# Eight-core hybrid decoder layer: the w_in transfers released by the landing of token block 0 instead of block 1

## The chip, the cores and the metric

The kernel runs on the 8 cores of one Trainium2 chip, each core with the same program and its own eighth of the batch. The metric is the device time in microseconds (us) of the slowest core. The profile shows one further execution, in which every core has a span (its first to its last instruction).

## What is computed

One layer of a hybrid decoder over a prompt (8 sequences of 2048 tokens, one a core) and 128 single-token samples (16 a core), width 1024. Cut to what matters here:

```python
xn = _rmsnorm(x, norm1_g)                       # x * rsqrt(mean(x*x) + EPS) * g
z = jnp.einsum('btd,de->bte', xn, w_in)         # 1024 -> 1792: x branch, gate, q, k, v
xr, gr, q, k, v = jnp.split(z, IN_SPLITS, axis=-1)
xc, new_conv = _causal_conv(xr, conv_buf, conv_w, conv_b)
hs, h_last = _rglru(xc, h0, ...)                # per-token linear scan
rec = (hs * jax.nn.gelu(gr)).astype(x.dtype)
att = _prompt_attention(q, k, v, attn_sinks)    # window of 128, learned sinks
mix = jnp.concatenate([_rmsnorm(rec, g1), _rmsnorm(att, g2)], axis=-1)
h = x + jnp.einsum('bte,ed->btd', mix, w_out)
y = h + swiglu_ffn(_rmsnorm(h, norm2_g))        # then a final RMSNorm
```

## The kernel before

A core works its 2048 tokens in four stages of 512 tokens, and each stage in four token blocks of 128 (index `s`, 0 to 3). Weights arrive in float32 and are held in bf16. The projection weight `w_in` is cut into 14 chunks of 128 columns, each [128 x 1024], written to the tile `WIN`; GpSimd issues their transfers, since they convert the type on the way (queue q0, software_dynamic, in the profile). SyncE issues the plain transfers (queue q1, hardware_dynamic). Both queues run on the same 16 DMA engines.

The order on every engine is written out by hand: a timetable of slots per stage is walked by each engine's program, and an engine executes its instructions in that order. Stage -1 (the start) projects the first 512 tokens, mixes them and leads into the feed-forward network, from which on TensorE has nearly gapless work.

The start runs like this:

- SyncE issues the identity, the small table `COLS`, the four token blocks of the first stage (`RES` <- `xp`, L1691, 512 KB each, semaphores l_res0 to l_res3), then the samples (`XSMP`, L1692). It then waits for the ninth `w_in` chunk (L1693) before it issues small sample states and the first three rows of `w_out` (L1584, into space of `RES`).
- GpSimd writes some constants (L1558 to L1565), waits at L1566, and then issues 17 transfers in one go: 14 chunks of `w_in` (L1568) in the order `WIN_ORDER`, with the two gate matrices `BDA` and `BDX` (L1570, L1571) and the attention mask (L1573) in between. Only behind these stand its first pieces of arithmetic: for each token block an addition and scaling (L1473) and a power (L1476), which turn the sum of squares into 1/rms.
- ScalarE squares and sums each token block (L1015) as it lands.
- VectorE multiplies the block by 1/rms (`XN`, L1223), waits for TensorE's transposes (L686), and evacuates them with the gain (`XT`, L1208). All four blocks must be there before the projection.
- TensorE first runs matmuls whose results nobody reads (`warm`, L895, two each, ten of these pairs). They wait for the first chunk of `w_in`. Five pairs stand ahead of the first transposes, four between the blocks' transposes. Then follow the transposes and the projection: L696 chunk by chunk, L710 for v.
- Later in the start VectorE scales rows of `w_out` (L1230) ahead of the first row maxima of attention (L1300).

```python
        def warm(_, n):
            pe.wait_ge(*after(f"l_win{WIN_ORDER[0]}"))
            ps = take(("warm", n), "warm", n)
            for _ in range(2):
                ins = e.matmul(ps[:, :], WIN[:, WIN_ORDER[0], 0, :], WIN[:, WIN_ORDER[0], 0:4, :], start=True, stop=True)
```

In `after("l_res1", 0)` the digit in the name is the token block and the second argument the stage.

Of the kernel before, what the change touches and what calls it, by code (L numbers as in the profile page):

```python
# [41 lines left out]
class Tally:  # L42
# [18 lines left out]
    def done(self, name, *key, by=1):  # L61
        s = SEM_OF.get(name, name)
        self.count[s] = self.count.get(s, 0) + by
        self.value[(name, key)] = s, self.count[s]
        self.step[(name, key)] = self.now
        return self.sem(s), by
# [4 lines left out]
    def after(self, name, *key):  # L71
        assert (name, key) in self.value or self.first, (name, key)
        s, value = self.value.get((name, key), (SEM_OF.get(name, name), 1))
        assert self.step.get((name, key), self.now) <= self.now, (name, key, self.step[(name, key)], self.now)
        return self.sem(s), value
# [350 lines left out]
def emit(nc, T, places):  # L426
    done, landed, after, latest = T.done, T.landed, T.after, T.latest
# [1039 lines left out]
    def pool_program(e):  # L1467
        T.now = (-2, 0)
        pool = Waits(e)
# [93 lines left out]
        e.memset(KT[:, 0:128], 0.0).then_inc(*done("kvinit"))  # L1563
        e.memset(VTOK[:, 7, :, 0:64], 0.0).then_inc(*done("kvinit"))
        e.memset(VTOK[:, :, :, 64:65], 1.0).then_inc(*done("kvinit"))  # L1565
        pool.wait_ge(*after("l_res1", 0))  # L1566
        for n, ch in enumerate(WIN_ORDER):
            e.dma_start(out=WIN[:, ch, :, :].rearrange("p k j -> p (k j)"), in_=win_d[ch]).then_inc(*landed(f"l_win{ch}"))  # L1568
            if n == 3:
# [137 lines left out]
    with nc.Block() as block:  # L1707
        block.tensor(pe_program)
        block.scalar(act_program)
        block.vector(dve_program)  # L1710
        block.gpsimd(pool_program)
        block.sync(sp_program)
# [112 lines left out]
```

## Time and profile before

| | us |
|---|---|
| median of 3 runs | 772.19 (771.18 to 772.98) |
| the profiled execution | 771.46 |
| its spans, cores 0 to 7 | 768.0, 766.9, 769.9, 767.3, 768.1, 769.4, 769.1, 768.0 |
| TensorE busy on core 2 | 720.1 (94% of the span) |
| ScalarE busy on core 2 | 342.0 (44%) |
| GpSimd busy on core 2 | 198.8 (26%) |

Core 2 is the slowest of the execution. Between its span of 769.9 us and the time of 771.46 us lie 1.56 us that no engine's instruction covers. GpSimd's issues of transfers take its time but aren't counted as busy in the page; in the timeline they stand with their duration. A share of the DMA engines over 1 means that transfers overlapped in the records.

### The profile page before, as it was taken

To read this page: it belongs to the slowest core of one execution; us is meant where nothing else is said; L and a number is where in the kernel's file an instruction comes from. 1 tells how busy PE (TensorE), PEld (TensorE's weight loads), DVE (VectorE), ACT (ScalarE), POOL (GpSimd) and SP (SyncE) were. 2 spreads that over 40 slices of the span, in tenths; PEclk is the share of its full clock that TensorE was granted. 3 is DMA by queue.
4 is the path that set the end of the run, shared out by engine and by line. 5 is a ranking of instruction groups with operands and counts; after the bars stand their busy time and mean duration, and the time that the engine had idled before them with its cause. 6 is when DMAs were issued, how large, how long until landed. Compare 5 with 4: busy or idle time off the path is not lost.

```text
span 769.9 us, 14798 instructions; the slowest of 8 cores (766.9 to 769.9 us)
## 1 busy us (share of the span) xinstructions
PE 720.1 (94%) x4644; PEld 355.3 (46%) x4644; DVE 447.5 (58%) x886; ACT 342.0 (44%) x642; POOL 198.8 (26%) x383
## 2 busy tenths in 40 slices
PE   1886699999989999999999999999999999999995
PEld 0433455545444545444555555544444444444442
DVE  0658874576577564666477563486575655523335
ACT  3198843765554342483744441457732423100102
POOL 4213732252534242223162230113130012000001
PEclk9998999999999999999999999999999999999999
DMA  7972546879998986598678585378964666845542
GB/s 162 161 257 58 137 108 142 155 143 195 203 209 148 208 163 127 131 227 230 163 160 220 129 187 151 100 212 231 178 204 111 154 141 173 261 130 171 152 131 114
DMA packets 74027, 127.75 MB, mean 166 GB/s; under 512 B 20336, under 2 KB 23824, under 8 KB 73792
## 3 DMA queue, kind: packets, MB, share of 16 engines
q1 hardware_dynamic: 56816, 97.12, 42.8%
q0 software_dynamic: 17136, 29.70, 26.5%
q8 instruction: 39, 0.64, 0.3%
q14 instruction: 36, 0.29, 0.1%
HBM read 127.35 MB, written 28.12 MB: 202 GB/s over the span
## 4 chain that ended last, share of the span: by engine, by line
PE 82%; DVE 6%; issue 4%; ACT 4%; POOL 3%; DMA 1%; DVEq 0%; SPq 0%; POOLq 0%; ACTq 0%
PE FB L842 36%; PE FB L871 18%; PE MB L696 8%; PE MB L811 6%; PE FB L860 1%; PE MB L686 1%; PE FB L696 1%; PE MB L822 1%; PE MB L774 1%; DMA RES<-xp 1%; ACT P L1095 1%; POOL WIN L1568 1%; PE MB L768 1%; PE MB L710 1%; PE MB L782 1%
## 5 line engine op out<-in xcount | busy, mean ns | idle before, releaser
L842 PE MATMUL FB<-XT,WF 128*128 128x512 bf16 x1408 | 320.1, 379 | 0.5 <-DVE RES L1360 0.4
L842 PEld LDWEIGHTS FB<-XT,WF 128*128 128x128 bf16 x1408 | 134.5, 98 | 158.1 <-issue 5.3
L871 PE MATMUL FB<-WF,FFT 128*128 128x512 bf16 x660 | 152.5, 380 | 0.1
L1127 ACT ACTIVATE TH<-FB 128x512 f32<-128x512 f32 x88 | 52.6, 598 | 172.5 <-PE FB L842 171.9
L1351 DVE SCALAR_TENSOR_TENSOR TH<-TH,FB 128x512 f32<-128x512 f32 x88 | 60.3, 685 | 98.7 <-PE FB L842 91.8
L1544 POOL DMA_DIRECT2D WF<-w_ffn x102 | 58.4, 573 | 179.5 <-PE FB L842 54.5
L871 PEld LDWEIGHTS FB<-WF,FFT 128*128 128x128 bf16 x660 | 61.9, 98 | 71.9 <-issue 4.3
L696 PE MATMUL MB<-XT,WIN 128*128 128x512 bf16 x336 | 78.6, 379 | 0.0
L1473 POOL TENSOR_SCALAR SM<-SM 128x1 f32<-128x1 f32 (+1 forms) x68 | 17.7, 261 | 230.1 <-ACT JUNK L1015 212.6
L1360 DVE TENSOR_TENSOR RES<-FB,RES 128x512 f32<-128x512 f32 x64 | 42.4, 690 | 50.7 <-PE FB L871 46.1
L1353 DVE SCALAR_TENSOR_TENSOR FFT<-FB,TH 128x512 bf16<-128x512 f32 x88 | 60.9, 692 | 9.4
L1015 ACT ACTIVATE JUNK<-RES 128x1024 bf16<-128x1024 f32 x36 | 37.9, 1054 | 57.5 <-DVE RES L1360 28.4
L1095 ACT ACTIVATE P<-MB,SM 128x256 bf16<-128x256 f32 (+1 forms) x114 | 44.1, 470 | 23.2 <-DVE SM L1296 23.0
L1296 DVE CUSTOM_DVE_ANT_0 MB<-MB,MASK,NSINK 128x256 f32<-128x256 f32 x96 | 40.8, 486 | 15.2 <-PE MB L768 15.2
L696 PEld LDWEIGHTS MB<-XT,WIN 128*128 128x128 bf16 x336 | 32.0, 98 | 36.3 <-issue 0.2
L1476 POOL TENSOR_TENSOR SM<-SM,PW 128x1 f32<-128x1 f32 (+1 forms) x68 | 43.0, 633 | 10.1
L1342 DVE SCALAR_TENSOR_TENSOR RES<-MB,SM,RES 128x512 f32<-128x512 f32 x27 | 20.0, 748 | 23.9 <-PE MB L811 23.9
L1524 POOL TENSOR_TENSOR SM<-SM,COLS 128x4 f32<-128x4 f32 x32 | 10.3, 321 | 90.3 <-DVE SM L1296 69.2
L1266 DVE SCALAR_TENSOR_TENSOR XC<-XR,COLS,XC 128x512 f32<-128x512 f32 x36 | 27.1, 751 | 4.7 <-DVE XC L1266 0.9
L811 PE MATMUL MB<-WOUT,ATT 128*128 128x512 bf16 x108 | 27.8, 380 | 0.0
L1226 DVE SCALAR_TENSOR_TENSOR XN<-RES,SM,GB 128x1024 bf16<-128x1024 f32 x16 | 20.5, 1281 | 10.7 <-PE MB L686 5.9
L811 PE MATMUL MB<-WOUT,REC 128*128 128x512 bf16 x96 | 24.6, 379 | 0.0
(278 smaller groups left out, 838.2 us busy)
## 6 DMA issues: line engine op xcount, KB each, us to landing
WF<-wf_scr SPq DMA_DIRECT2D x162, 256.0 KB, 3.1
WF<-w_ffn POOLq DMA_DIRECT2D x94, 256.0 KB, 6.0
wf_scr<-WF SPq DMA_DIRECT2D x64, 256.0 KB, 6.8
RES<-xp SPq DMA_DIRECT2D x16, 512.0 KB, 7.5
y_p<-RES SPq DMA_DIRECT2D x16, 512.0 KB, 6.6
XSTG<-xp SPq DMA_DIRECT2D x9, 512.0 KB, 6.7
RES<-w_out SPq DMA_DIRECT2D x8, 512.0 KB, 6.3
WIN<-w_in POOLq DMA_DIRECT2D x14, 256.0 KB, 14.6
```

Source lines behind the costliest of these rows:

```text
L696: ins = e.matmul(ps[:, :], WIN[:, ch, c, :], XT1[key[1] % 2][:, c, :], start=(c == 0), stop=(c == 7))
L811: ins = e.matmul(ps[:, :], x, WOUT[:, c, dh * 512:(dh + 1) * 512], start=(c == 0), stop=(c == 7))
L842: ins = e.matmul(FB[ib][:, :], w, XT2[:, c, :], start=(c == 0), stop=(c == 7))
L871: ins = e.matmul(FB[s][:, :], FFT[:, fl * 512 + s * 128:fl * 512 + (s + 1) * 128], w, start=(fl == 0), stop=(fl == HF - 1))
L1095: e.activation(P[m % 2][:, hc * 256 + no_prev(u, m // 2):(hc + 1) * 256], MB.of(("sc", u, m, hc // 2))[:, (hc % 2) * 256 + no_prev(u, m // ...
L1127: e.activation(TH[:, f % 2, :], FB[2 * fl % 4][:, :], AF.Tanh, scale=0.5).then_inc(*done("th", t, f))
L1296: e.tensor_tensor_reduce(sc, sc, MASK[:, :], scale=-1.0, scalar=NSINK[:, 4 * cp + hc:4 * cp + hc + 1], op0=ALU.add, op1=ALU.min, accum_out ...
L1351: e.scalar_tensor_tensor(TH[:, f % 2, :], TH[:, f % 2, :], 1.0, FB[(2 * fl + 1) % 4][:, :], ALU.add, ALU.mult).then_inc(*done("thu", t, f))
L1353: e.scalar_tensor_tensor(FFT[:, fl * 512:(fl + 1) * 512], FB[2 * fl % 4][:, :], 0.5, TH[:, f % 2, :], ALU.mult, ALU.mult).then_inc(*done(" ...
L1360: e.tensor_tensor(x, FB[s][:, :], x, ALU.add).then_inc(*done("add", t, h, dh, s))
L1476: e.tensor_tensor(dst, src, col if n == 1 else col.broadcast_to([src.shape[0], n]), ALU.pow).then_inc(*done(names[1], *key))
L1544: e.dma_start(out=WF[:, n % NW, 0:width(n)], in_=wf_d[n % UNITS, :, 0:width(n)]).then_inc(*landed(*unit_landed(n)))
```

## The change

One semaphore name. GpSimd's wait ahead of its 17 transfers is for the landing of token block 0 instead of token block 1.

```diff
         e.memset(VTOK[:, :, :, 64:65], 1.0).then_inc(*done("kvinit"))
-        pool.wait_ge(*after("l_res1", 0))
+        pool.wait_ge(*after("l_res0", 0))
         for n, ch in enumerate(WIN_ORDER):
             e.dma_start(out=WIN[:, ch, :, :].rearrange("p k j -> p (k j)"), in_=win_d[ch]).then_inc(*landed(f"l_win{ch}"))
```

No instruction moves on any engine. On GpSimd, where the wait stands, the difference of the two orders is one row (in brackets the semaphore that it waits for):

```order
@@ -12,5 +12,5 @@
 L1564 MEMSET VTOK 128x2x64
 L1565 MEMSET VTOK 128x16
-L1568 DMA WIN<-w_in 128x1024 [waits s_l_res1]
+L1568 DMA WIN<-w_in 128x1024 [waits s_l_res0]
 L1568 DMA WIN<-w_in 128x1024 x3
 L1570 DMA BDA<-bd 128x512
```

The constants ahead of the wait and the transfers behind it stay as they were; only the event that lets the first of them go is another.

## Rows read from the trace of the kernel before

**Rows 1.** Page: chain that ended last, shares of the span by engine.

```profile
PE 82%; DVE 6%; issue 4%; ACT 4%; POOL 3%; DMA 1%; DVEq 0%; SPq 0%; POOLq 0%; ACTq 0%
```

**Rows 2.** Chain of waits, core 2, first 30 us: start, duration, what.

```profile
2.44 7.62 DMA RES<-xp
...
10.67 0.78 POOL WIN L1568
...
19.97 0.20 POOL SM L1473
```

**Rows 3.** Timeline, core 2: start, duration, engine, line, operation, [idle before, releaser].

```profile
10.67 2.38 POOL L1568 DMA_DIRECT2D WIN<-w_in  x4 [8.84 <-DMA RES<-xp]
...
23.49 0.19 POOL L1473 TENSOR_SCALAR SM<-SM 128x1 f32<-128x1 f32 x1
```

**Rows 4.** Core 2, the first RES transfer alone: issue duration, start, time to landing.

```profile
L1691 SPq DMA_DIRECT2D RES<-xp x1: 432/432/432, 2.0 to 2.0; - x1
...
DMA to landing us min/median/max: 5.2/5.2/5.2
```

**Rows 5.** Timeline, ScalarE on core 2, the squares of blocks 1 and 3.

```profile
10.20 1.06 ACT L1015 ACTIVATE JUNK<-RES 128x1024 bf16<-128x1024 f32 x1 [1.54 <-DMA RES<-xp]
...
12.79 1.06 ACT L1015 ACTIVATE JUNK<-RES 128x1024 bf16<-128x1024 f32 x1 [0.20 <-DMA RES<-xp]
```

**Rows 6.** Timeline, TensorE on core 2, warm matmuls, transposes, projection.

```profile
17.30 3.57 PE L895 MATMUL MB<-WIN 128*128 128x512 bf16 x8 [17.30 <-DMA WIN<-w_in]
20.67 1.06 PE L895 MATMUL FB<-WIN 128*128 128x512 bf16 x2
21.99 0.72 PE L686 MATMUL FB<-IDB,XN 128*128 128x128 bf16 x8 [0.26 <-DVE XN L1223]
...
29.30 3.61 PE L696 MATMUL FB<-XT,WIN 128*128 128x512 bf16 x16 [1.82 <-DVE XT L1208]
```

**Rows 7.** Core 2, the first WIN transfer alone: issue duration, start, time to landing.

```profile
L1568 POOL DMA_DIRECT2D WIN<-w_in x1: 775/775/775, 10.7 to 10.7; - x1
...
DMA to landing us min/median/max: 6.5/6.5/6.5
```

**Rows 8.** Stretches, core 2: five engines' busy time, granted clock, DMA share, GB/s.

```profile
11.50:12.00 0.50, 0.00 (x0) 0.00 (x0) 0.00 (x0) 0.50 (x1) 0.50 (x2) 1.00 0.40 156
...
12.50:13.00 0.50, 0.00 (x0) 0.00 (x0) 0.00 (x0) 0.30 (x3) 0.50 (x2) 1.00 0.00 0
13.00:13.50 0.50, 0.00 (x0) 0.00 (x0) 0.00 (x0) 0.50 (x1) 0.50 (x2) 1.00 0.60 25
```

**Rows 9.** Timeline, core 5: ScalarE's first square, GpSimd's first issue, transposes, projection.

```profile
6.66 1.06 ACT L1015 ACTIVATE JUNK<-RES 128x1024 bf16<-128x1024 f32 x1 [0.70 <-DMA RES<-xp]
...
9.44 0.78 POOL L1568 DMA_DIRECT2D WIN<-w_in  x1 [7.61 <-DMA RES<-xp]
...
20.77 0.61 PE L686 MATMUL FB<-IDB,XN 128*128 128x128 bf16 x8 [2.27 <-DVE XN L1223]
...
28.09 2.10 PE L696 MATMUL FB<-XT,WIN 128*128 128x512 bf16 x9 [1.30 <-DVE XT L1208]
```

**Rows 10.** Timeline, core 2, VectorE's first w_out row and first row maxima.

```profile
42.95 0.76 DVE L1230 TENSOR_SCALAR WOUT<-RES,COLS 128x1024 bf16<-128x1024 f32 x1 [4.00 <-DMA RES<-w_out]
...
44.74 0.76 DVE L1300 TENSOR_REDUCE SM<-MB 128x2 f32<-128x256 f32 x2 [1.03 <-PE MB L768]
```

**Rows 11.** Timeline, TensorE, first feed-forward matmuls on core 2.

```profile
122.90 1.89 PE L842 MATMUL FB<-XT,WF 128*128 128x512 bf16 x8
```

**Rows 12.** The same on core 5.

```profile
122.06 1.89 PE L842 MATMUL FB<-XT,WF 128*128 128x512 bf16 x8
```

**Rows 13.** Timeline, TensorE on core 3 ahead of its projection.

```profile
22.78 1.06 PE L895 MATMUL FB<-WIN 128*128 128x512 bf16 x2
...
27.02 0.60 PE L895 MATMUL FB<-WIN 128*128 128x512 bf16 x2
28.15 2.10 PE L696 MATMUL FB<-XT,WIN 128*128 128x512 bf16 x9 [0.54 <-DVE XT L1208]
```

## The prediction

> **What bounds the kernel now.** I read the shares of the chain first: TensorE holds 82% of it and GpSimd only 3% [rows 1]. So the middle of the kernel is matmul work that this edit doesn't touch; what it can move is the head, and a head that moves carries everything behind it along, as long as no other wait takes over. Then the chain in order of time shows who holds the head: the transfer of token block 1 until 10.06 us (2.44 + 7.62), GpSimd's first w_in issue at 10.67, and at 19.97 GpSimd's first piece of the norm [rows 2]. Between these two stand the 17 issues and nothing else: 19.97 - 10.67 = 9.30 us. The norm's inputs had long been there: the square of block 1 began at 10.20, that of block 3 at 12.79 [rows 5]. So the norm is late only because GpSimd's queue is in order and the issues stand ahead of it; they stand late because of the wait, in which GpSimd sat idle for 8.84 us [rows 3]. Behind it, VectorE and TensorE follow step by step until the projection begins at 29.30, where TensorE had waited 1.82 us for XT [rows 6]. From the first issue to the projection it is 29.30 - 10.67 = 18.63 us on core 2, and 28.09 - 9.44 = 18.65 us on core 5 [rows 3, 6, 9]: on a core whose first issue came 1.23 us earlier, the projection came 1.21 us earlier. That is the experiment of this change, made by chance between two cores.
>
> **What the edit removes.** Block 0 was issued at 1.97 and took 5.2 us, so it landed at 7.2 [rows 4]; block 1 landed at 10.06. GpSimd's issue followed the landing by 10.67 - 10.06 = 0.61 us [rows 2]. With the new wait it begins at 7.2 + 0.6 = 7.8 us on core 2, which is 2.9 us earlier. On core 5, ScalarE's first square began on block 0's landing at 6.66 [rows 9]; on core 2 the square that block 1 released began at 10.20, and GpSimd 0.47 us behind it [rows 3, 5]. So core 5's issue would begin at 6.66 + 0.47 = 7.1, 2.3 us earlier. The 17 issues cost what they cost, 9.30 us; none is added.
>
> **What it adds: two queues at once.** The first w_in packets appeared on the DMA engines at about 13.0, 2.3 us after the first issue, and between 12.5 and 13.0 the engines moved nothing; they moved 156 GB/s in the half microsecond from 11.5 [rows 8]. With the issue at 7.8 the first packets come at 10.1, while blocks 2 and 3 still travel. Three things could suffer.
>
> Block 3's norm: it landed by 12.79 [rows 5] and GpSimd asks for it at 23.49 [rows 3], so at 23.49 - 2.9 = 20.6 then. Its square takes 1.06 us plus a read of some 0.2; it may land as late as 19.3. Nearly 7 us of cover: cost nothing. Blocks 1 and 2 have landed or nearly so when the packets come.
>
> The warm matmuls: this one has a price. The first w_in chunk landed 6.5 us after its issue [rows 7], TensorE's ten warm matmuls began at 17.30, the last two at 20.67 and 21.1, and the first transposes at 21.99 had waited only 0.26 us for XN [rows 6]. So on core 2 the warm matmuls are as late as the norm within 0.26 us. If the chunk still takes 6.5 us from its issue, TensorE keeps pace. If it doesn't, everything beyond 0.26 us is lost. Bounds: below, nothing (the engines were idle and slow to start when it travelled before: 25 GB/s at 13.0 to 13.5 [rows 8], and that start would now pass beside block 3's data); above, 2.4 us, the whole time from 10.1 to 12.5 in which the blocks' data hold the engines, less 0.26. I take 0.5 on core 2: nearer to the lower end, because the engines' idle stretch is what the stream would fill and because core 5 shows 2.27 us of idle time ahead of the same transposes [rows 9], with a chunk as soon there. On core 5 the loss is nothing up to that 2.27.
>
> The later weights: once the w_in stream runs, it and w_out fill the engines until w_out's first row lands at 42.95 and VectorE goes on. The stream moves forward only by what idle time it fills, some 1.7 us by the shares below 1 between 11.5 and 14.5 (the first and last of these stretches: [rows 8]), not by 2.9. The first row maxima behind that row had 1.03 us of waiting for TensorE of their own [rows 10]: of the 1.2 us by which w_out falls behind, 1.0 is covered and 0.2 remains, on VectorE, in a stretch where the chain runs through ScalarE. I cost it at nothing, and 0.2 at the outside. The samples' block (L1692) is used far later.
>
> The Trainium skill's page "DMA: Bandwidth & Descriptors", section "Queues, rings and completion order", says that a DMA engine takes turns between the queues that have work, packet by packet. By that rule the blocks' rest and the first chunks share the engines from 10.1 and the first chunk comes late; this speaks against the edit and is the first rival's mechanism. Ahead of 13 us core 2 has only one of the two queues loaded, so these rows neither bear it out nor speak against it.
>
> **How much of it arrives at the end.** Core 2 began its projection 1.21 us behind core 5 and its feed-forward network 122.90 - 122.06 = 0.84 us behind [rows 11, 12], and its span is 0.5 us longer. So a shift at the head survives for the most part; other differences of cores of this size come on top. A shift of all cores together meets no fixed point that I find: all later transfers are released by the engines' own progress.
>
> **The sum.** Core 2: 769.9 - 2.9 + 0.5 = 767.5. Core 5: 769.4 - 2.3 = 767.1. The other cores' spans are 769.1 and below, and I take them to gain about as core 5 does; core 2 stays the slowest. Against the profiled execution's own 771.46 that is 2.4 us less, 769.1 with the 1.56 us outside the span. The median of the runs stood 0.7 us above it at 772.19, so there 769.8.
>
> **The rivals.**
>
> The shift holds: 769.8, between 769.2 (no loss at the warm matmuls) and 770.6. For: two cores with the same 18.6 us behind different starts.
>
> First rival, a wait in the place of the one removed: the first w_in chunk shares the engines with the blocks and lands 1.9 us later than its issue would have it, so TensorE's warm matmuls hold the transposes. Loss 1.9 - 0.3 = 1.6 on core 2, gain 2.9 - 1.6 = 1.3: 770.9. For: only 0.26 us of cover on core 2. Against: on core 5, 2.27 us.
>
> Second rival, the edit does nothing that can be seen: block 0 and block 1 land close together in most executions, or w_out's row at 42.95 holds VectorE, and the head's gain is absorbed ahead of the feed-forward network. 772.2. Against: the landings stand 2.9 and 2.3 us apart here, and w_out lacks 0.2 us at most.
>
> Third rival, slower: TensorE's clock. The warm matmuls exist to bring it from its low level (1.2 GHz) to its high one (2.4 GHz). On core 2 eight of them took 3.57 us, about 0.42 each, and the projection's 16 took 3.61, about 0.215 each [rows 6]. On core 3 a pair still took 1.06 us at 22.78, after an idle gap, and one 0.60 at 27.02; the projection began 1.1 us later [rows 13]. If w_in lands early against the norm, the gap grows and the rise comes after the projection has begun; each matmul of 512 columns at the low level costs 0.205 more. It decides against the edit once 12 of them fall there (12 x 0.205 = 2.4), and measurably so from 19. If the first four chunks of eight matmuls (two of the x branch, k, the first of q) all did, the time would be 772.2 - 2.4 + 32 x 0.205 = 776.4. Against: the gap gets shorter, not longer, if w_in loses ground to the blocks, and on core 3, with a gap, the projection still started at full pace. The Trainium skill's page "TensorE: Matmul & The Clock Gate", section "What's actually happening", says that the low level is the default and activity lifts it; by that rule a start at the low level is what one gets back after idling, which rows 13 agree with.
>
> **Chances.** The shift holds 0.68; first rival 0.20; second 0.07; third 0.05. About 0.2% (1.5 us) is what a measurement of this kernel can tell from no change: below 770.65 is faster, above 773.7 slower. The first case lies below that bound, the first and second rival within it, the third above. So faster 0.68, same 0.27, slower 0.05. The range: from 768.8 (the full 2.9 of core 2, and the spread of a median of runs that lie 1.8 us apart) up to 772.2, which takes in both middle rivals.
>
> **What would show it.** In the changed kernel's profile GpSimd's first issue stands near 7.8 us and its first norm step 9.3 us behind it, near 17.1; the first transposes 11.3 us behind the first issue if TensorE's warm matmuls keep pace, and with an idle time for XN ahead of them; if instead they follow the last warm matmul without idle time, the first rival is at work, and the difference from 11.3 is its price. The projection should begin near 26.9 on core 2. Block 3's square may begin a microsecond or two later, harmlessly. The idle stretch of the DMA engines near 12.5 should be gone. VectorE's wait ahead of the row maxima shrinks from 1.03 to nearly nothing. A first feed-forward matmul near 120.5 with an unchanged end would tell that the gain is lost in the matmul part, and that my argument on a shift is wrong. Block 0 and block 1 landing within a microsecond of each other on the slowest core would make the edit worthless.

## The result and the profile after

The changed kernel took 769.47 us (median of 6 runs) against 772.21 us for the kernel before: a ratio of 0.9965, with a 95% interval of 0.9954 to 0.9976, so 1.9 to 3.6 us faster. One of the six runs of each kernel fell in a slower state of the chip (828.19 and 825.14 us), and the ratio is taken from the other five. The prediction on record was 769.8. The profiled execution took 770.0 us; its spans by core were 765.5, 767.0, 765.0, 768.5, 765.5, 764.9, 766.5 and 765.5 us. The slowest core is now core 3; core 2, the slowest before, has 765.0.

The lines of core 2 that answer to those of before. GpSimd in the timeline (start, duration, operation, idle time before it), which answers to [rows 2, 3]:

```profile
7.80 2.38 POOL L1568 DMA_DIRECT2D WIN<-w_in  x4 [5.97 <-DMA RES<-xp]
...
17.13 0.19 POOL L1473 TENSOR_SCALAR SM<-SM 128x1 f32<-128x1 f32 x1
...
20.65 0.19 POOL L1473 TENSOR_SCALAR SM<-SM 128x1 f32<-128x1 f32 x1
```

The first issue stands at 7.80 us, which is the 7.8 forecast, and the norm 9.33 us behind it. ScalarE's squares of blocks 1 and 3, which answer to [rows 5]:

```profile
10.94 1.06 ACT L1015 ACTIVATE JUNK<-RES 128x1024 bf16<-128x1024 f32 x1 [2.19 <-DMA RES<-xp]
...
13.65 1.06 ACT L1015 ACTIVATE JUNK<-RES 128x1024 bf16<-128x1024 f32 x1
```

Block 1 came 0.74 us later than before and block 3 0.86 us; GpSimd asks for block 3 at 20.65, so neither is missed. TensorE, against [rows 6]:

```profile
15.25 3.57 PE L895 MATMUL MB<-WIN 128*128 128x512 bf16 x8 [15.25 <-DMA WIN<-w_in]
18.62 1.06 PE L895 MATMUL FB<-WIN 128*128 128x512 bf16 x2
19.47 1.44 PE L686 MATMUL FB<-IDB,XN 128*128 128x128 bf16 x16
...
26.59 3.61 PE L696 MATMUL FB<-XT,WIN 128*128 128x512 bf16 x16 [1.82 <-DVE XT L1208]
```

The transposes now follow the last warm matmul without waiting for XN (no bracket). They stand 11.67 us behind the first issue instead of 11.32, and the projection 18.79 us behind it instead of 18.63: 0.35 us are lost at the transposes and 0.16 at the projection. The DMA engines in the stretches of [rows 8] (the last two columns are their busy share and GB/s):

```profile
11.50:12.00 0.50, 0.00 (x0) 0.00 (x0) 0.00 (x0) 0.50 (x2) 0.50 (x2) 1.00 1.03 225
12.00:12.50 0.50, 0.00 (x0) 0.00 (x0) 0.00 (x0) 0.21 (x2) 0.50 (x2) 1.00 1.25 217
12.50:13.00 0.50, 0.00 (x0) 0.00 (x0) 0.00 (x0) 0.50 (x1) 0.50 (x2) 1.00 1.04 193
13.00:13.50 0.50, 0.00 (x0) 0.00 (x0) 0.00 (x0) 0.50 (x2) 0.50 (x2) 1.00 1.01 176
```

The hole at 12.5 us is filled. The first w_in transfer alone, as in [rows 7], took longer from issue to landing:

```profile
L1568 POOL DMA_DIRECT2D WIN<-w_in x1: 775/775/775, 7.8 to 7.8; - x1
...
DMA to landing us min/median/max: 7.3/7.3/7.3
```

VectorE's first w_out row and first row maxima, as in [rows 10], with 2.20 us of waiting for TensorE between them instead of 1.03, and TensorE's first feed-forward matmul, as in [rows 11]:

```profile
39.09 0.75 DVE L1230 TENSOR_SCALAR WOUT<-RES,COLS 128x1024 bf16<-128x1024 f32 x1 [2.84 <-DMA RES<-w_out]
42.03 0.76 DVE L1300 TENSOR_REDUCE SM<-MB 128x2 f32<-128x256 f32 x2 [2.20 <-PE MB L768]
...
119.07 1.89 PE L842 MATMUL FB<-XT,WF 128*128 128x512 bf16 x8
```

Core 5, against [rows 9]: ScalarE's first square no longer waits for block 0 but for VectorE's small tables, and the transposes still wait for XN, though only 0.57 us instead of 2.27.

```profile
7.34 1.06 ACT L1015 ACTIVATE JUNK<-RES 128x1024 bf16<-128x1024 f32 x1 [0.52 <-DVE DER L1460]
7.47 2.38 POOL L1568 DMA_DIRECT2D WIN<-w_in  x4 [5.64 <-DMA RES<-xp]
...
18.80 0.61 PE L686 MATMUL FB<-IDB,XN 128*128 128x128 bf16 x8 [0.57 <-DVE XN L1223]
...
26.10 3.61 PE L696 MATMUL FB<-XT,WIN 128*128 128x512 bf16 x16 [1.82 <-DVE XT L1208]
```

Over the eight cores (means of the starts in the timeline) the first issue moved from 9.74 to 7.82 us, 1.92 us, and the projection from 28.36 to 26.47 us, 1.89 us. So the change did at the head what it says, and the head passed it on.

### The profile page after: what moved, and what is told of

It reads as the page before. It is cut to its first block, busy times and chain, and to the rows that moved or that the text cites. A ratio compares the mean times of both kernels' runs of the same rounds, so it can differ in the third digit from the quotient of the medians.

```text
span 768.5 us, 14798 instructions; the slowest of 8 cores (764.9 to 768.5 us)
## 1 busy us (share of the span) xinstructions
PE 721.0 (94%) x4644; PEld 355.7 (46%) x4644; DVE 448.4 (58%) x886; ACT 342.4 (45%) x642; POOL 198.7 (26%) x383
## 4 chain that ended last, share of the span: by engine, by line
PE 82%; DVE 5%; issue 5%; ACT 3%; POOL 3%; DMA 1%; DVEq 0%; POOLq 0%; SPq 0%; ACTq 0%
PE FB L842 36%; PE FB L871 17%; PE MB L696 8%; PE MB L811 6%; PE FB L696 2%; PE FB L860 1%; PE MB L686 1%; PE MB L822 1%; PE MB L774 1%; POOL WIN L1568 1%; ACT P L1095 1%; PE MB L768 1%; DMA RES<-w_out 1%; DMA RES<-xp 1%; PE MB L710 1%
## 5 line engine op out<-in xcount | busy, mean ns | idle before, releaser
L696 PE MATMUL MB<-XT,WIN 128*128 128x512 bf16 x336 | 78.5, 379 | 0.0
L696 PEld LDWEIGHTS MB<-XT,WIN 128*128 128x128 bf16 x336 | 32.0, 98 | 36.3 <-issue 0.2
```

The costliest lines, as they stand in the source:

```text
L696: ins = e.matmul(ps[:, :], WIN[:, ch, c, :], XT1[key[1] % 2][:, c, :], start=(c == 0), stop=(c == 7))
```

## The experiments

The theory to be tested: the gain is the norm's, since its first step stands behind the 17 issues in GpSimd's order; a microsecond at the first issue is a microsecond at the end, until another wait ends last. Rivals: the gain is that of weights which land earlier; or the head's shift is absorbed. In all tables and sentences below, "projection" is the mean over the eight cores of the start of the first projection matmul (L696) in one profiled execution, and changes of time are the ratio's part of some 772 us.

### The dose: a later and an earlier release

```diff
-        pool.wait_ge(*after("l_res0", 0))
+        pool.wait_ge(*after("l_res3", 0))
```

> The changed kernel with GpSimd's wait put on the landing of block 3, the other way from the change. In the profile of before block 3 landed so that GpSimd's first issue would begin some 3.1 us later than it did (ScalarE's fourth square plus 0.47 us, 2.6 to 4.2 us later by core). Theory (every microsecond of the first issue is a microsecond of the whole): about 3.1 us slower than the kernel before, 775.3 us, ratio 1.004, with the projection still 18.6 us behind the first issue. Rival (other work covers the head, a shift does not arrive): within 1 us of before. Rival (w_in beside the token blocks on the DMA engines is what matters): here nothing travels beside it, so the first chunk should land sooner after its issue than 6.5 us, but that would not bring the time back.

Measured: 774.96 us, ratio 1.0040 (1.0026 to 1.0055), 3.1 us slower than before. The first issue stood at 13.09 us on the mean, the projection at 31.69: 18.6 us behind it once more, and 3.33 us later than before. The first chunk landed 4.8 us after its issue on the mean of the cores, against 5.3 before and 6.9 in the changed kernel: with no token block beside it, it travels faster, and it brings nothing back. The middle of the interval (2.0 to 4.2 us) is the theory's number. A shift of the head isn't absorbed, in this direction.

```diff
-        pool.wait_ge(*after("l_res0", 0))
+        pool.wait_ge(*after("l_cols"))
```

> The changed kernel with GpSimd's wait put on the landing of the small table COLS, which lies ahead of all token blocks: first issue near 5.3 us instead of 7.8. Theory: the norm on GpSimd comes 2.5 us earlier again, near 14.6, but w_in now shares the DMA engines with all four token blocks; the first chunk lands no sooner than about 12.5 to 14.5 us, the ten warm matmuls behind it take 4.3 us, so TensorE's transposes follow them directly, and the gain over the changed kernel is 0.5 to 1.5 us: 768.0 to 769.0, ratio to before about 0.995. Rival (contention costs nothing): 2.5 us faster than the changed kernel, 767.0. Rival (contention costs more than it brings: blocks 1 to 3 land late and the norms wait for them): no faster than the changed kernel, 769.5 to 771.

Measured: 769.08 us, ratio 0.9965 (0.9951 to 0.9979), the same as the changed kernel and not the 0.5 to 1.5 us better that I had expected, although GpSimd's norm came 2.0 to 3.8 us earlier still. Core 1, timeline, shows who holds it:

```profile
5.21 2.38 POOL L1568 DMA_DIRECT2D WIN<-w_in  x4 [3.38 <-DMA COLS<-cols]
...
14.51 0.19 POOL L1473 TENSOR_SCALAR SM<-SM 128x1 f32<-128x1 f32 x1
...
15.53 1.06 ACT L1015 ACTIVATE JUNK<-RES 128x1024 bf16<-128x1024 f32 x1 [3.07 <-DMA RES<-xp]
15.88 3.57 PE L895 MATMUL MB<-WIN 128*128 128x512 bf16 x8 [15.88 <-DMA WIN<-w_in]
...
20.10 1.08 PE L686 MATMUL FB<-IDB,XN 128*128 128x128 bf16 x16
```

The norm's first step is at 14.51, but the first chunk, now sharing the engines with four token blocks, took 10.0 us on the mean of the cores and landed no sooner than in the changed kernel. The warm matmuls waited for it, and the transposes followed them directly. Block 3's square slipped to 15.53. Here my first rival rules: the wait that was removed is replaced by the chunk's landing.

### Data or norm

Eight constant writes, one after the other, between the last issue and the norm, beside the new wait:

```diff
                 e.dma_start(out=MASK[:], in_=mask_d).then_inc(*landed("l_mask"))
+        for n in range(8):
+            e.memset(PAD[:], 0.0).then_inc(*done("pad", n))
+            pool.wait_ge(*after("pad", n))
         pool.wait_ge(*after("pw", 1))
```

> The changed kernel (w_in released by block 0) with eight small constant writes on GpSimd, each waiting for the one before, between the last issue and the first norm step: about 2.8 us of padding, so that the data come early as in the changed kernel and the norm late as in the kernel before. Theory (the gain is the norm's, which stands behind the issues on GpSimd): the gain is gone, 772.0 to 772.4, ratio to before 1.000. Rival (the gain is that of the weights' landing): 769.5, ratio 0.9965.

Measured: 771.84 us, ratio 1.0005 (0.9996 to 1.0015). Core 2:

```profile
7.26 2.38 POOL L1568 DMA_DIRECT2D WIN<-w_in  x4 [5.42 <-DMA RES<-xp]
...
14.33 3.57 PE L895 MATMUL MB<-WIN 128*128 128x512 bf16 x8 [14.33 <-DMA WIN<-w_in]
16.34 2.62 POOL L1575 MEMSET PAD<- 128x128 bf16 x8
...
19.27 0.19 POOL L1473 TENSOR_SCALAR SM<-SM 128x1 f32<-128x1 f32 x1 [0.30 <-POOL PAD L1575]
```

The first chunk lands as early as in the changed kernel (14.65 us on the mean against 14.73), the norm comes 2.7 us later behind its issue, and the gain is gone. The norm's first step is thus 0.7 us later than in the kernel before (19.71 against 19.05) and the time 0.4 us longer, with an interval from -0.3 to 1.2. That settles the rival of the weights' landing, which had put 769.5: early data alone are worth nothing that can be measured.

The other half, on the kernel before: the wait for block 1 stays, and the last five chunks are issued behind the fourth norm step.

```diff
+        win(0, 9)                       # the first nine chunks, BDA, BDX and MASK, as before
...
                 power(SM[0:R, ro:ro + 1], SM[0:R, so:so + 1], 1, 1.0 / D, EPS, 0, ("rv", "rs"), kind, u, s)
+                if kind == "n1" and u == 0 and s == 3:
+                    win(9, NLOAD)       # the other five
```

> The kernel before (w_in released by block 1) with the last five w_in chunks issued behind the four norm steps instead of ahead of them: data late, norm about 2.7 us early (first norm step 6.6 us behind the first issue instead of 9.3). Theory: the norm is early, but the warm matmuls still wait for the first w_in chunk; where these end (chunk landing plus 4.3 us) behind the norm, they hold the transposes. On the profile of before they would hold core 2 entirely (0.3 us gained) and cores 3, 5 and 6 hardly (2.3 to 2.7 gained); the slowest core decides, so 770.0 to 771.5, ratio about 0.998. Rival (weights' landing): no gain, 772.2. The five late chunks must not be missed: chunk 9 is used 15 us or more after its new issue.

Measured: 769.75 us, ratio 0.9976 (0.9967 to 0.9984), 1.9 us faster than before, with w_in released as late as before. It is a little better than I expected. The projection moved to 26.47 on the mean, but unevenly: 25.25 us on core 0, where the chunk had landed at 14.90, and 28.02 us on core 2, where it landed at 16.41. On cores 0, 1, 2, 4, 6 and 7 the transposes had no wait for XN left; on cores 3 and 5 some 0.5 us. So the norm alone gives a gain, up to where the warm matmuls hold the transposes. A second wait shows here already: on cores 0, 4, 5, 6 and 7 VectorE took the first row maxima directly behind w_out's first row, 15.7 to 16.4 us behind the projection's start, where it is 15.4 us on every core of the kernel before and of the changed kernel.

### What holds the head next

In the changed kernel both waits end within some tenths of a microsecond. I took them away one by one. First three of the five warm pairs ahead of the transposes cut to one small matmul each:

```diff
-            for _ in range(2):
-                ins = e.matmul(ps[:, :], WIN[:, WIN_ORDER[0], 0, :], WIN[:, WIN_ORDER[0], 0:4, :], start=True, stop=True)
+            for _ in range(1 if n in (10, 3, 8) else 2):
+                w = 128 if n in (10, 3, 8) else 512
+                ins = e.matmul(ps[:, 0:w], WIN[:, WIN_ORDER[0], 0, :], WIN[:, WIN_ORDER[0], 0:w // 128, :], start=True, stop=True)
```

> The changed kernel with three of the five warm pairs ahead of the first transposes cut to one matmul of 128 columns each: they then end about 2.2 us behind the first chunk's landing instead of 4.3. In the changed kernel the transposes follow the norm (idle 0.35 to 0.76 us for XN on five cores) or the warm matmuls by a hair (three cores). Theory: nothing gained but that hair, 769.3, ratio to the changed kernel's 0.9965 about the same. Rival (TensorE's clock pays): less work ahead means the low level lasts into transposes and projection; a projection of 24 matmuls at the low level costs 24 x 0.205 = 4.9 us, 774.

Measured: 769.45 us, ratio 0.9973 (0.9963 to 0.9984). The transposes stood 2.0 us behind the norm's first step on all eight cores, having waited 1.2 to 2.7 us for XN, and the projection at 26.19. No gain clear of the changed kernel's, and no clock paid for: the granted clock was 1.00 on all eight cores from 14 to 57 us.

> The changed kernel (block 0 releases w_in), the last five w_in chunks issued behind the four norm steps, and the three warm pairs cut as in few_warm. First norm step 6.65 us behind the first issue, near 14.4; transposes from the norm at 16.4, from the shortened warm matmuls (chunk landing near 14.8 plus 2.2) at 17.0. Theory: transposes near 17.0 instead of 19.2 and the gain passes on: 2.2 us under the changed kernel, 767.3, ratio to before 0.994. Rival (w_out's first row, which lands near 40 us, holds VectorE ahead of the first row maxima once its cover is used up): 1 us or less under the changed kernel, 768.5 to 769.5. Rival (clock stays low into the projection): slower than the changed kernel.

Its edit is that of norm_early and that of few_warm together, on the changed kernel. Measured: 768.87 us, ratio 0.9960 (0.9948 to 0.9973). The projection began at 23.96 us, 2.5 us before the changed kernel's, but of these hardly 0.4 us arrived. Core 2 shows where they went:

```profile
23.61 3.61 PE L696 MATMUL FB<-XT,WIN 128*128 128x512 bf16 x16 [1.82 <-DVE XT L1209]
...
40.11 0.75 DVE L1231 TENSOR_SCALAR WOUT<-RES,COLS 128x1024 bf16<-128x1024 f32 x1 [6.84 <-DMA RES<-w_out]
40.78 0.75 DVE L1301 TENSOR_REDUCE SM<-MB 128x2 f32<-128x256 f32 x2
```

VectorE waits 6.84 us for w_out's first row and takes the row maxima directly behind it, 17.2 us behind the projection's start instead of 15.4. That was my second rival's mechanism, and past the changed kernel it bites. It isn't alone in this execution: on cores 1, 2 and 6 the granted clock was 0.50 from 47 to 49 us, and these three are its slowest (766.2, 765.9 and 766.1 us, against 762.2 to 764.5 for the others).

The warm matmuls freed of w_in altogether, fed from the identity and released by block 1:

```diff
-            pe.wait_ge(*after(f"l_win{WIN_ORDER[0]}"))
+            pe.wait_ge(*after("idb"))
+            pe.wait_ge(*after("l_res1", 0))
             ps = take(("warm", n), "warm", n)
-            for _ in range(2):
-                ins = e.matmul(ps[:, :], WIN[:, WIN_ORDER[0], 0, :], WIN[:, WIN_ORDER[0], 0:4, :], start=True, stop=True)
+            for m in range(8):
+                ins = e.matmul(ps[:, (m % 4) * 128:(m % 4 + 1) * 128], IDB[:, :], IDB[:, :], start=True, stop=True)
```

> As early_few_warm, but with all warm matmuls fed from the identity (8 of 128 columns each, as much work as two of 512) and released by block 1's landing instead of the first w_in chunk. They run from about 10 to 14.5 us. Transposes then wait for the norm alone, near 16.4. Theory: 2.8 us under the changed kernel, 766.7, ratio to before 0.993. Rival (w_out's first row holds VectorE): 1 to 1.8 us under it, near 768. The gap of about 2 us on TensorE between warm matmuls and transposes may drop the clock ahead of the projection; on three cores of the kernel before such a gap did no harm.

Measured: 768.44 us, ratio 0.9963 (0.9950 to 0.9976): the projection at 23.93, the time of early_few_warm. The 2.8 us are not there, nor are the 1.0 to 1.8 us that the rival of w_out's row had left. The row does hold VectorE: it waits 5.6 to 7.1 us for it, and the row maxima stand 1.4 us later behind the projection than in the changed kernel. The clock did fall behind the early warm matmuls (0.50 for 3.4 to 6.8 us between 14 and 23 us, on seven of eight cores). From the transposes to the projection it took 7.5 to 7.8 us instead of the 7.2 to 7.3 of early_few_warm, but 7.8 on core 6 too, which kept its clock.

> w_table (wait on the small table, first issue near 5 us, all 17 issues ahead of the norm) with the warm matmuls of id_warm_early. In w_table the transposes stood 4.2 us behind the first chunk's landing on all cores, with the norm done 2 to 4 us before. Theory (there the warm matmuls' wait for the chunk is all that held it): transposes at norm plus 2.0, near 16.2 instead of 19.0, 2 to 2.8 us under w_table: 766.5. Rival (blocks 2 and 3, delayed beside w_in until 14 to 16 us, hold their norms): the fourth norm step would wait for its square and the projection begin near 23.3 at the soonest on the slowest core: 767.5. Rival (w_out's row): 768.

Measured: 767.88 us, ratio 0.9956 (0.9943 to 0.9968); the projection at 24.14, where w_table had 26.00. The warm matmuls' wait for the chunk was indeed what held w_table, but of the 1.9 us at the projection only some 0.7 arrived, with VectorE waiting 4.7 to 7.4 us for w_out's row.

### The w_out row out of the way

```diff
-          (-1, 'woutc', 0): (24,),
+          (-1, 'woutc', 0): (30,),
```

On VectorE this puts L1230 from ahead of the first two pairs of row maxima to behind the two that follow. Alone, on the changed kernel:

> The changed kernel with VectorE's scaling of the first w_out row moved from ahead of the first two pairs of row maxima to behind them (slot 24 to 30). In the changed kernel the row maxima waited for TensorE 0.8 to 2.2 us behind the row, so the row costs nothing there. Theory (the row is covered in the changed kernel and binds only further on): the same time as the changed kernel, 769.5, ratio to before 0.9965. Rival (it took part of the change's gain already): 0.2 to 0.8 us under it.

Measured: 769.84 us, ratio 0.9977 (0.9968 to 0.9986). Its interval overlaps that of the changed kernel, and no gain shows. The row maxima stand 15.4 us behind the projection's start on every core of both kernels: in the changed kernel the row is covered, as I had costed it.

> early_few_warm with the first w_out row behind the first row maxima. There the projection began 2 to 3 us sooner than in the changed kernel, but VectorE waited 5.6 to 7.3 us for the row and took the row maxima at once behind it: 17.0 us behind the projection's start instead of 15.4. Theory: 1.0 to 1.6 us come back, ratio to before 0.994 to 0.995 (767.3), with TensorE again the one for which the row maxima wait. Rival (clock, low near 47 us on three cores of early_few_warm where a chunk took 3.4 us instead of 1.7): as early_few_warm, 0.996.

In spite of its short name it has all of early_few_warm's edit, and the moved row. Measured: 767.27 us, ratio 0.9938 (0.9926 to 0.9950). Core 2 again:

```profile
24.11 3.61 PE L696 MATMUL FB<-XT,WIN 128*128 128x512 bf16 x16 [1.82 <-DVE XT L1209]
...
39.56 0.76 DVE L1301 TENSOR_REDUCE SM<-MB 128x2 f32<-128x256 f32 x2 [5.79 <-PE MB L768]
```

15.45 us again, with VectorE waiting for TensorE. One edit that is worth nothing on the changed kernel is worth 1.7 us on this one. None of the eight cores shows the low clock between 46 and 50 us, as three of early_few_warm did. How the 1.7 us divide between the row maxima and this fall of the clock, and whether the late row maxima brought it about, was not tried.

> id_warm_table (wait on the small table, warm matmuls on the identity) with the first w_out row behind the first row maxima. Theory: 0.5 to 1.6 us under id_warm_table, ratio to before 0.994. Rival (clock): no gain over id_warm_table, 0.9956.

Measured: 767.05 us, ratio 0.9937 (0.9925 to 0.9949), 1.5 us better than without the moved row.

> id_table_row_later with the last five w_in chunks behind the norm steps as well: first norm step 6.65 us behind an issue near 5.2 us, 11.9; the fourth step waits for block 3's square (begun 12.3 to 15.0 in id_warm_table, 1.3 us long), so the projection begins 5.8 us behind some 15 to 16.5: near 21.5 instead of 24. Theory: up to 2 us under id_table_row_later if weights keep up, 765.5. Rival (the w_in stream, which fills the DMA engines until 35 us, now sets the pace: v's chunk lands near 24 and the later ones up to 38): no more than 0.5 us under it.

Measured: 765.93 us, ratio 0.9923 (0.9911 to 0.9935), 5.9 us faster than the kernel before and the fastest of all. The projection began at 22.06 us. The weights kept up: TensorE shows no wait for a chunk. On core 2 the fourth norm step now waits for its block:

```profile
15.77 1.06 ACT L1016 ACTIVATE JUNK<-RES 128x1024 bf16<-128x1024 f32 x1 [3.09 <-DMA RES<-xp]
...
17.08 0.19 POOL L1474 TENSOR_SCALAR SM<-SM 128x1 f32<-128x1 f32 x1 [1.97 <-ACT JUNK L1016]
```

The same wait stands on cores 1, 4 and 7 (0.45 to 1.14 us); on the other four GpSimd had none. So what ends last at the head has gone round: from GpSimd's issues over the warm matmuls and w_out's row to the token blocks themselves, on half of the cores.

### All of it in one table

| kernel | projection, us | against before | time against before, us |
|---|---|---|---|
| w_block3 | 31.69 | +3.33 | +3.1 |
| norm_late | 29.05 | +0.69 | +0.4 |
| before | 28.36 | 0 | 0 |
| row_later | 26.78 | -1.58 | -1.8 |
| norm_early | 26.47 | -1.89 | -1.9 |
| the changed kernel | 26.47 | -1.89 | -2.7 |
| few_warm | 26.19 | -2.17 | -2.1 |
| w_table | 26.00 | -2.36 | -2.7 |
| few_warm_row_later | 24.25 | -4.11 | -4.8 |
| id_table_row_later | 24.12 | -4.24 | -4.9 |
| id_table_early_row | 22.06 | -6.30 | -5.9 |
| id_warm_table, row in place | 24.14 | -4.22 | -3.4 |
| early_few_warm, row in place | 23.96 | -4.40 | -3.1 |
| id_warm_early, row in place | 23.93 | -4.43 | -2.9 |

All but the last three follow the projection one to one within some 0.8 us, about the half width of the intervals of the times. The last three gain 0.8 to 1.5 us less than their projection, and they are those in which w_out's row holds the row maxima most. Counted at the start of the first row maxima (mean over the cores), against before, they stand at -3.24, -3.01 and -2.98 us, for times of -3.4, -3.1 and -2.9: at that place they are back in line.

## Why the prediction was right, and where not

The direction, the mechanism and the time hold: forecast 2.4 us off, measured 2.7, with an interval from 1.9 to 3.6. By its steps:

- **The release.** Forecast 7.8 us on core 2 and 7.1 on core 5; measured 7.80 and 7.47. On core 5 block 0 came later than in the execution before. The mean gain of the first issue, 1.92 us, is less than the 2.9 and 2.3 on which the sum stood: core 2's block 1 had been late in the execution that I read (10.06 us, where most cores had it near 9).
- **The pass-on.** The 18.6 us between first issue and projection held on every core, but for the price below: 18.5 to 18.8 in the changed kernel, and 18.6 in w_block3. Norm_late and norm_early show that it is GpSimd's order which makes them.
- **The price at the warm matmuls.** Forecast 0.5 us on core 2; 0.35 at the transposes, 0.16 at the projection. So this term of the sum was three times too large, and the upper bound of 2.4 less 0.26 far too wide: the chunk took 0.8 us longer than the 6.5 before. I put the first chunk's loss to the idle stretch of the engines, and that is what it filled. Core 5's cover shrank from 2.27 to 0.57 us, which my sentence on it had not costed: the mean from issue to landing rose from 5.3 to 6.9 us, 1.6 us, about what the first rival named. It stayed covered on five cores and nearly so on the other three. The rule of the Trainium skill, page "DMA: Bandwidth & Descriptors", section "Queues, rings and completion order", that an engine takes turns between queues, agrees with this: the chunk takes 4.8, 5.3, 6.9 and 10.0 us with ever more of the token blocks beside it.
- **Block 3's norm.** 0.86 us later, of nearly 7 allowed. Right.
- **w_out's row.** I had it fall 1.2 us behind and leave next to nothing. It fell 0.6 us behind: landing from 40.9 to 39.6 on the mean of the cores, the projection by 1.9; the waiting time behind it went from a mean of 2.1 to 1.5 us. Right that it costs nothing, wrong by half on the size, and right that it is among the waits that come next: row_later and few_warm_row_later bracket it. On core 2 even the direction was wrong: the wait ahead of the row maxima, which was to shrink from 1.03 us to nearly nothing, grew to 2.20, since the row landed 3.9 us earlier there and the projection began only 2.7 us earlier.
- **The slowest core.** This step failed: "core 2 stays the slowest" at 767.5. Core 2 ended at 765.0 and core 3 at 768.5. At the projection core 3 was level with the others (26.61). It lost most of its time at 49 us, in one chunk of the projection that took 3.56 us where core 0 took 1.67 for seven of the eight matmuls. Core 3 and then core 0:

```profile
48.66 0.38 PE L774 MATMUL MB<-IDB,P 128*128 128x128 bf16 x4 [0.64 <-ACT P L1095]
48.89 3.56 PE L696 MATMUL FB<-XT,WIN 128*128 128x512 bf16 x8
```

```profile
48.72 0.38 PE L774 MATMUL MB<-IDB,P 128*128 128x128 bf16 x4 [0.63 <-ACT P L1095]
49.16 1.67 PE L696 MATMUL FB<-XT,WIN 128*128 128x512 bf16 x7
```

  The stretches of core 3 (the third column from the end is TensorE's granted clock) name the cause:

```profile
47.00:48.00 1.00, 0.26 (x4) 0.19 (x4) 0.59 (x2) 1.00 (x5) 0.00 (x0) 1.00 0.91 348
48.00:49.00 1.00, 0.36 (x6) 0.36 (x6) 0.59 (x3) 0.98 (x5) 0.00 (x0) 0.97 1.23 311
49.00:50.00 1.00, 1.00 (x4) 0.30 (x2) 0.70 (x3) 0.99 (x2) 0.00 (x0) 0.50 0.73 225
50.00:51.00 1.00, 1.00 (x4) 0.34 (x3) 0.00 (x0) 1.00 (x2) 0.21 (x1) 0.50 0.81 328
```

  From 49 us the granted clock was 0.50, the low level of 1.2 GHz, after two microseconds in which TensorE was busy a quarter and a third of the time. Core 0 ran the same instructions within 0.1 us of the same time and kept the high level. So a lowered clock did cost time, my third rival's mechanism, but far from the place at which I looked for it, on one core of eight, and for some 1.7 us. Core 3 lost about 1.0 us more at 94 us in the same way (below). Three cores of early_few_warm show the same: 66.7 to 66.8 us from the projection to the first w_out matmul instead of 64.4 to 65.2. The slowest core of an execution is thus partly a matter of which core it hits. That the sum came out near, although its two cores were the wrong ones, is part luck: the two terms that it was made of, 2.9 less 0.5, were one core's, and the slowest core of another execution carries other delays.
- **The share that arrives.** I read from two cores that most of a shift survives. The table above says: all of it, both ways, within the measurement, as long as w_out's row does not hold the row maxima.

Core 2's own gain is larger than its head explains: 2.7 us at the projection, but 3.8 at the first feed-forward matmul (122.90 to 119.07) and 4.9 in the span. The first 1.1 of these 2.2 us are the clock's. The first eight w_out matmuls (L802) of core 2, before and then after, each with its stretch:

```profile
93.64 1.60 PE L802 MATMUL MB<-WOUT,REC 128*128 128x512 bf16 x4 [0.22 <-DVE WOUT L1230]
95.03 1.91 PE L802 MATMUL FB<-WOUT,REC 128*128 128x512 bf16 x4
...
94.00:96.00 2.00, 2.00 (x7) 0.71 (x5) 1.68 (x3) 1.52 (x5) 1.76 (x4) 0.50 0.17 19
```

```profile
90.87 1.02 PE L802 MATMUL MB<-WOUT,REC 128*128 128x512 bf16 x4 [0.17 <-DVE WOUT L1230]
91.73 1.03 PE L802 MATMUL FB<-WOUT,REC 128*128 128x512 bf16 x4
...
90.00:92.00 2.00, 1.51 (x10) 0.80 (x11) 1.51 (x5) 0.72 (x2) 1.77 (x4) 1.00 0.67 123
```

Before, they ran at the low level (0.50), after the change at the high one (1.00). This sorts all cores of both profiles. Where these matmuls ran at the high level throughout, the first feed-forward matmul stood 92.5 us behind the projection (cores 1, 3 and 4 before, six cores after). Where the clock was low there, it stood 93.5 to 94.0 us behind (cores 0, 2, 5, 6 and 7 before, core 1 after), and 95.45 on core 3, which had the fall at 49 us besides. So 1.1 us of core 2's gain between these two profiles is where the clock fell, and not the head. That the change has to do with it isn't shown: in one execution of each, two cores of row_later and six of few_warm had the fall at this place. What the last 1.1 us of core 2 are stays open.

## What to carry to other kernels

When an engine both issues transfers and computes, read the issues as work: here 17 of them stood for 9.3 us ahead of four small arithmetic steps on which the whole head hung, and the event that released the issues was the event that released the arithmetic. Ask of such a block which half the next engine needs, data or arithmetic, and test it by delaying one alone. When a wait is taken from the head, list what ends within a microsecond of it before making the next edit: an edit that is worth nothing now (the moved w_out row) may be worth 1.7 us after the next.

## What the runs showed of the hardware

The same transfer of one w_in chunk took 4.8 us from issue to landing with no token block beside it and 10.0 us beside four token blocks of 512 KB; an earlier issue by 2.9 us (w_table against the changed kernel, 4.96 against 7.82 on the mean) brought no earlier landing at all. And TensorE's clock falls on some cores and not on others that run the same instructions. In the kernel before it was at 0.50 for 3 us or more between 20 and 27 us on cores 1, 3, 5 and 6, whose transposes had waited 2.3 to 3.2 us for XN, and not on the other four, which had waited 0.3 to 1.4 us; but in w_block3 core 1 waited 2.63 us and kept the high level, and core 2 waited 1.42 us and lost it. In the kernel before these falls cost the projection nothing that shows (18.63 to 18.66 us behind the first issue, against 18.53 to 18.63 on the other cores), as its start hung on the norm; at the first w_out matmuls the fall cost 1.0 to 1.5 us.
